# The projections of the attention pass as pairs of 64-column tiles of TensorE

## The edit

A new helper issues each projection matmul as two matmuls, one for columns 0 to 63 of the stationary operand into partitions 0 to 63 of the bank, one for columns 64 to 127 into partitions 64 to 127, each at its own tile position, both with the same moving operand of 512 columns. K, Q, V and output projections inside the attention pass use it; the order of the work, the banks, the waits and the semaphores stay. The number of projection matmuls and of their weight loads goes from 1984 to 3968 each. The output projections of the last tile, which run within the last pass, stay as they were.

```diff
+            def both_halves(b, w, c, x, kc):
+
+                for h in range(2):
+                    i = pe.matmul(ps[b][h * 64:h * 64 + 64, :], lhsT=w[:, c + h * 64:c + h * 64 + 64], rhs=x, start=kc == 0,
+                                  stop=kc == 7, skip_group_check=True, tile_position=(0, h * 64))
+                return i
+
             def qk_group(nm, t, p):
...
                 for kc in range(8):
-                    i = pe.matmul(ps[b], lhsT=w[:, kc * 512 + p % 4 * 128:kc * 512 + p % 4 * 128 + 128], rhs=x[:, kc, :],
-                                  start=kc == 0, stop=kc == 7)
+                    i = both_halves(b, w, kc * 512 + p % 4 * 128, x[:, kc, :], kc)
                     if kc == 7:
                         i.then_inc(B.full[b], 1)
                     yield
@@ v_group
                 for kc in range(8):
-                    i = pe.matmul(ps[b], lhsT=x[:, kc, tb * 128:tb * 128 + 128], rhs=w[:, kc * 512:kc * 512 + 512],
-                                  start=kc == 0, stop=kc == 7)
+                    i = both_halves(b, x[:, kc, :], tb * 128, w[:, kc * 512:kc * 512 + 512], kc)
@@ o_group
                 for kc in range(8):
-                    i = pe.matmul(ps[b], lhsT=ao[(t + NT) % 2][:, kc, tb * 128:tb * 128 + 128], rhs=w[:, kc * 512:kc * 512 + 512],
-                                  start=kc == 0, stop=kc == 7)
+                    i = both_halves(b, ao[(t + NT) % 2][:, kc, :], tb * 128, w[:, kc * 512:kc * 512 + 512], kc)
```

## The program it belongs to

```python
CHUNK, N_HEADS, HEAD_DIM, LEFT_CHUNKS = 64, 16, 64, 8
BAND = (LEFT_CHUNKS + 1) * CHUNK                      # 576 keys for each query chunk

def chunked_rel_attention(x, w_qkv, rel_bias, w_o):   # x (8, 4096, 1024)
    q, k, v = jnp.split(x @ w_qkv, 3, axis=-1)
    ...
    def one_chunk(args):                              # own chunk and the 8 before it
        sc = jnp.einsum('bqhd,bkhd->bhqk', qc, kb).astype(jnp.float32) * scale + bias
        sc = jnp.where((key_pos >= 0)[None, None, None, :], sc, NEG_INF)
        pr = jax.nn.softmax(sc, axis=-1).astype(vb.dtype)
        return jnp.einsum('bhqk,bkhd->bqhd', pr, vb)
    out = lax.map(one_chunk, (q, jnp.arange(nc)))
    ...
    return out @ w_o
```

## Where the time went without the edit

| what | value |
|---|---|
| time, median of 3 (lowest to highest) | 3302.5 us (3301.61 to 3302.92) |
| span of the profiled execution, slowest core (all cores) | 3293.2 us (3284.1 to 3293.2) |
| granted TensorE clock, mean by core | 0.993 to 0.994 |
| busy: TensorE matmul, weight loads, VectorE, ScalarE, GpSimd | 97%, 43%, 64%, 43%, 21% of the span |
| chain that ended last | 94% TensorE matmul |
| projection matmuls L513 (K, Q), L525 (V), L540 (output) | 1024, 512, 448; 7%, 3%, 3% of the chain |
| window 1900 to 2300 us (400 us): matmul, VectorE, ScalarE busy | 396.98, 285.89, 252.17 us |

### Profiler output for the unedited kernel

One profiled execution on the slowest core, in us unless ns is written; L12 is line 12 of the kernel. 1 busy time (PEld: TensorE's weight loads), 2 busy tenths in 40 slices (PEclk: granted clock), 3 DMA queues, 4 the chain that ended last, 5 costly groups with the idle time before them and its releaser, 6 DMA issues.

```text
span 3293.2 us, 54806 instructions; the slowest of 8 cores (3284.1 to 3293.2 us)
## 1 busy us (share of the span) xinstructions
PE 3210.6 (97%) x17232; PEld 1417.7 (43%) x17232; DVE 2103.3 (64%) x3367; ACT 1407.2 (43%) x2164; POOL 683.9 (21%) x774
## 2 busy tenths in 40 slices
PE   7999996999999999999999999999999999999998
PEld 3444442444444444444444444444444444444443
DVE  4777782748557567484466666678566485575665
ACT  4556541334334333242666676664233242242331
POOL 5565602022021220220000000000220220211202
PEclk9999998999999999999999999999999999999999
DMA  8888989789798897694545444448556464563561
GB/s 152 165 174 181 181 214 223 198 246 228 174 266 210 202 241 215 211 236 145 164 167 179 148 164 157 161 167 267 190 183 198 146 197 160 174 214 128 175 210 64
DMA packets 210487, 615.22 MB, mean 187 GB/s; under 512 B 112192, under 2 KB 112448, under 8 KB 167872
## 3 DMA queue, kind: packets, MB, share of 16 engines
q1 hardware_dynamic: 203040, 544.43, 52.1%
q0 software_dynamic: 7168, 67.29, 15.1%
HBM read 561.50 MB, written 141.56 MB: 213 GB/s over the span
## 4 chain that ended last, share of the span: by engine, by line
PE 94%; SPq 1%; DMA 1%; issue 1%; DVE 1%; ACT 1%; POOL 0%; another core or an unknown queue 0%; DVEq 0%; POOLq 0%; ACTq 0%
PE psb L325 40%; PE psb L491 17%; PE psb L333 10%; PE psb L513 7%; PE psb L540 3%; PE psb L525 3%; PE psb L643 2%; PE psb L424 2%; PE psb L629 2%; PE psb L469 2%; PE psb L601 1%; PE psb L606 1%; PE psb L479 1%; PE psb L635 1%; PE psb L377 1%
## 5 line engine op out<-in xcount | busy, mean ns | idle before, releaser
L325 PE MATMUL psb<-xb,ring 128*128 128x512 bf16 x6368 | 1381.5, 379 | 3.0 <-DMA ring<-wsrc 3.0
L325 PEld LDWEIGHTS psb<-xb,ring 128*128 128x128 bf16 x6368 | 623.3, 98 | 756.0 <-issue 6.6
L789 ACT ACTIVATE cb<-psb,zero,vec 128x512 f32<-128x512 f32 x352 | 272.8, 775 | 862.3 <-PE psb L325 859.8
L491 PE MATMUL psb<-ring,gbuf 128*128 128x512 bf16 x2640 | 573.8, 380 | 2.2 <-DVE ple L1065 2.2
L491 PEld LDWEIGHTS psb<-ring,gbuf 128*128 128x128 bf16 x2640 | 258.6, 98 | 315.1 <-issue 4.8
L895 DVE TENSOR_TENSOR R<-R,psb 128x512 f32<-128x512 f32 x128 | 83.2, 679 | 463.0 <-PE psb L491 445.7
L850 ACT ACTIVATE Pt<-psb,zero 128x1024 bf16<-128x1024 f32 (+3 forms) x312 | 329.1, 1076 | 111.7 <-PE psb L606 109.1
L1248 POOL TENSOR_TENSOR rs<-mv,epst 128x1 f32<-128x1 f32 x128 | 37.4, 292 | 1514.9 <-DVE mv L903 1514.9
L781 ACT ACTIVATE ge<-cb,vec 128x512 f32<-128x512 f32 x352 | 253.4, 720 | 227.4 <-DVE cb L1003 227.2
L1279 POOL TENSOR_TENSOR R<-R,alpha_t 128x1024 f32<-128x1024 f32 x64 | 149.4, 2357 | 743.4 <-DMA R<-res 743.4
L1000 DVE SCALAR_TENSOR_TENSOR cb<-psb,vec,cb 128x511 f32<-128x511 f32 x352 | 263.7, 749 | 48.4 <-ACT gh L793 15.2
(11 more groups left out here) (121 smaller groups left out, 3032.5 us busy)
## 6 DMA issues: line engine op xcount, KB each, us to landing
ring<-wc SPq DMA_DIRECT2D x304, 1024.0 KB, 7.0
res<-R SPq DMA_DIRECT2D x96, 512.0 KB, 9.5
R<-res SPq DMA_DIRECT2D x96, 512.0 KB, 10.6
wc<-wsrc POOLq DMA_DIRECT2D x46, 1024.0 KB, 15.8
zrow<-zn SPq DMA_DIRECT2D x96, 256.0 KB, 9.7
ring<-wc SPq DMA_DIRECT2D x32, 768.0 KB, 16.7
X<-xN SPq DMA_DIRECT2D x32, 512.0 KB, 11.5
out<-R SPq DMA_DIRECT2D x31, 512.0 KB, 3.6
```

The costliest lines, as they stand in the source:

```text
L325: i = pe.matmul(ps[b], lhsT=w[:, kc * 512 + col:kc * 512 + col + 128], rhs=src[:, kc, :], start=kc == 0, stop=kc == 7)
L491: i = pe.matmul(ps[bs[tb]], lhsT=gbuf[:, j, tb * 128:tb * 128 + 128], rhs=slot(L)[:, j8 * 512:j8 * 512 + 512], start=j == 0, stop=j == NFF ...
L789: act.activation(out=cb[j % 3][:, :], in_=ps[b], func=AF.Identity, bias=zero[:, :], scale=vcol(dw, 2 * NFF + j)).then_inc(*c_act.up((s, t, ...
```

## Forecast, written ahead of the run

The prediction took TensorE to bound the attention pass (busy 397 of 400 us). A saving of 22 us less 5 us coming back, about 17 us, gave 3285.5 us, range 3273 to 3302.

## Measured

The edit hardly moved the run time (-0.49%).

The kernel takes 3286.0 us (median of 20 runs) against 3302.6 us (median of 20 runs) before: ratio 0.9951, 95% interval 0.994 to 0.9962, about 16 us less. The span of the profiled execution, slowest core, is 3285.2 us (3271.9 to 3285.2 us over the cores); the granted clock is 0.992 to 0.994, as it was.

A forecast was written before the change was run, and what follows sets the result against it.

The forecast's parts named there:

- The saving per round: Between projections and products with V: a 0.10 to 0.15 us delay falls away in about 183 rounds, 18 to 27 us.
- pairs keep pace: Attention pass projections: a pair of 64-column tiles takes 0.216 to 0.219 us, 0 to 6 us more over 1984 pairs.
- What was to come back at the entry: Change from scores to projections: stays, perhaps longer as two weight loads take 0.14 us, not 0.10; up to 7 us back.
- The way to a slower kernel: Projection pairs: if two 64-column loads can't be hidden, 0.233 us a pair, about 3316 us; chance of slower 0.11.
- 22 less 5: Attention pass sum: 22 us saved by the shape change that goes, less 5 us coming back, about 17 us.

## Afterwards

### Why the prediction was right, and which terms were off

**Main cause: a change of the array's shape in each round is gone.** TensorE bounds the attention pass (busy 676 of 687 us before). Before, the projections used the whole array (128 columns) and the products with V that follow them two 64-column tiles; the first of those products came 96 ns late (median), its weight load starting with it and not ahead. With the projections in the same 64-column shape the delay is 0 ns (median), the load runs 0.21 us ahead, and the sum of delays there falls from 25.2 to 9.3 us over 178 places. The pass went from 687.1 to 671.0 us, the kernel from 3302.6 to 3286.0 us (ratio 0.994 to 0.9962).

That the shape makes the delay, and not quicker half-width matmuls, the place or a wait, was shown by three changed kernels. With K and Q alone in pairs, over half of the projections, the kernel took as long as before (ratio 0.999 to 1.001): of the 178 changes of shape ahead of the products with V 116 stayed, and 54 new ones stood between Q and V. With four 32-column tiles the delay was back at 96 ns and so was the time (ratio 0.9997 to 1.0018). With full and pair in turn, about 1800 more changes of shape, the kernel took 175 us more than before (one run). The Trainium skill ("TensorEngine Tiling (Array Packing)", Key Properties) says that a change of the tiling mode drains TensorE; the traces show a delay that fits this, 0.096 us for one change and 0.11 to 0.13 us where changes follow each other after each matmul, but not the draining itself.

**The saving per round was mis-sized by mixing two things.** The prediction took 0.10 to 0.15 us a round, 18 to 27 us, from two places of the timeline. The 0.10 us was the change of shape. The 0.15 us was not: at that place the products with V wait until VectorE has released the bank that they write, and start 0.771 us after the release before as after, since TensorE's sequencer still takes six more waits, one every 0.106 us. In 24 of 178 rounds the delay held a wait, in 21 of them this one with two or six waits behind it, 10.4 us in sum before and about 9.5 us after. So the changed shape gave back 15.8 us there: 154 rounds x 0.096 us = 14.8 us, and the rest from those 24.

**A part of the saving was not foreseen.** A change of shape also delays the second pair behind it, since that pair's load starts later behind the first pair's matmul, 0.03 us (1966.62 to 1966.65 before) against 0.01 us (1963.93 to 1963.94 after). From the first 256-column pair to the next it was 0.14 us (1966.62 to 1966.76) and is 0.11 us (1963.93 to 1964.04). Inside the products with V and denominators the pass gained 3.4 us.

**That pairs keep pace was right.** The prediction expected 0.216 to 0.219 us a pair, 0 to 6 us more in all. From start to start projections took 379.7 us / 1749 = 0.217 us before, and pairs 383.3 / 1749 = 0.219 us, 3.6 us more in all. The halves of a pair start 3 to 5 ns apart in 1893 of 1928 pairs, 28 to 61 ns in the other 35. The Trainium skill ("TensorE: Matmul & The Clock Gate", Part 3) puts about 4 ns on each further tile of a pack; the trace agrees for those 1893.

**What was to come back at the entry came in another place.** The prediction set up to 7 us for the change from scores to projections, since two loads take 0.14 us and one 0.10 us. The 0.14 us was read at a place with a wait for a bank, like the 0.15 us above; elsewhere two loads take 0.11 us together. The delay stayed (95 ns before, 93 ns after). What came back stands mostly one matmul later: the second projection behind the scores starts 239 ns after the first in the mean, against 226 ns before, while later ones follow at 216 ns in both kernels: 179 x 0.0133 = 2.4 of the 3.6 us that came back.

**The way to a slower kernel did not come.** It needed 0.233 us a pair because loads could not be hidden; pairs took 0.219 us. The 0.233 us was busy time of the convolution's matmuls over their sets, which counts the tail of the last matmul of each run; from start to start the same sets stand 0.219 us apart. The loads were hidden with 64-column tiles, and with four 32-column tiles too (32 matmuls in 1.91 us).

The forecast of about 17 us (22 less 5) is near the measured 16 since both terms were too large: the saving was 15.8 + 3.4 = 19.2 us, and 3.6 us came back. That two errors nearly cancel is luck; that the change of shape is what goes, and that pairs keep pace, is not.

Left open: what holds TensorE for the 96 ns, and why no weight load runs ahead across a change. That the load's own duration is the 96 ns does not fit the records: at a change the load starts 2 to 4 ns before its matmul, so the 96 ns pass before the load begins, and the price is 99 ns where the load takes 93 ns and 96 ns where it takes 106 ns. That the array first runs empty would fit, but no run shows it by itself.

### To carry to other kernels

Count the changes of the array's shape along TensorE's order of work, not the matmuls: each costs about 0.1 us on a bound TensorE, and a stage pays only where the shape on both sides of a boundary becomes the same, so half of such a change can bring nothing. A full-width matmul can be written as two 64-column halves at nearly no cost, to match narrow neighbours. When a delay is read from a timeline, take the median over all such places: a place that also waits, here for a bank, gives a price too high, and the instruction that ends at the same moment need not be the one waited for: look up which semaphore it updates.

### What the runs showed of the hardware that was not expected

- The price of a change does not hang on which shapes meet: 95 ns from 64 rows to full width, 96 from full width or from 32-column tiles to 64-column tiles, 99 from 64-column tiles to full width and from 64-column tiles to 64 rows, 93 from 64 rows to 64-column tiles (medians). It hangs more on what stands just before: where the only score pair of a round, itself just behind a change, is followed by the output projections, it is 106 ns into full width and 104 ns into 64-column tiles.
- Across a change of shape no weight load ran ahead: its lead is 2 to 4 ns at the median, against 214 ns between 512-column matmuls of one shape.
- TensorE's sequencer took one semaphore wait every 0.106 us, even where it had long been fulfilled: seven in a row put 0.771 us between a bank's release and the matmul that waits for it.
- Full-width and half-width matmuls can accumulate into the same bank in turn; it costs 0.107 us into the pair and 0.12 to 0.13 us out of it.
